# Keys and values of the second group's cross attention requested from ScalarE's queue, and a reordered state chain, in a one-core layer kernel

## The edit

Where the keys and values are asked for, and the order of the chain.

The second group's keys (KTB) and values (VV), 1 MB for the prompt tiles and 1 MB for the sample tile each, were asked for by SyncE among its weight blocks, after all output products. Now ScalarE asks for them: the prompt's keys at the fifth output product, the rest at the eighth; and each half has its own semaphore, so tiles 2 and 3 wait for the prompt's halves alone. In the chain all z products stand ahead of s1 of tile 2, s4n stands ahead of the next tile's s2, and s4 one product later. One gathered slot fewer is pulled ahead of a1 of tile 2 and one more ahead of a1 of tile 4 (they are one behind the other in the list), and the last two mo products (tiles 3 and 4) no longer release the held one-hot products (`gb`) or take slots; these are released at the turn of tile 2.

```diff
-        s += z[3:4] + cs(7) + i("gc", 0, 1, 2)
+        s += z[3:4] + cs(7) + z[4:6] + i("gc", 0)
         vca = lambda m: i("v", m) + [("ca", g, m)]
         oa = [("oa", 1, m) for m in range(4)]
-        s += [("s1", 2)] + z[4:5] + [("s2", 2)] + z[5:6] + i("gc", 3) + [("s2b", 2), ("s3", 2)] + i("gb", 0) + [("s3b", 2), ("s1", 3)] + i("gb", 1)
-        s += [("s2", 3), ("s4n", 2)] + i("gb", 2) + [("s4", 2)] + i("gb", 3) + [("s2b", 3), ("s3", 3)] + vca(0) + [("s3b", 3), ("s1", 4)] + vca(1)
-        s += [("s2", 4), ("s4n", 3)] + vca(2) + [("s4", 3)] + vca(3) + [("keep", g, "u"), ("s2b", 4), ("s3", 4)] + oa[0:1] + [("s3b", 4)] + oa[1:2]
+        s += [("s1", 2)] + i("gc", 1) + [("s2", 2)] + i("gc", 2, 3) + [("s2b", 2), ("s3", 2)] + i("gb", 0) + [("s3b", 2), ("s1", 3)] + i("gb", 1)
+        s += [("s4n", 2), ("s2", 3)] + i("gb", 2, 3) + [("s4", 2), ("s2b", 3), ("s3", 3)] + vca(0) + [("s3b", 3), ("s1", 4)] + vca(1)
+        s += [("s4n", 3), ("s2", 4)] + vca(2) + vca(3) + [("s4", 3), ("keep", g, "u"), ("s2b", 4), ("s3", 4)] + oa[0:1] + [("s3b", 4)] + oa[1:2]
...
-PULLED = {("a1", 2): 4, ("a1", 4): 4}
+PULLED = {("a1", 2): 3, ("a1", 4): 5}
+WITH_TURN = [("mo", 1, 3, t) for t in (3, NP)]
...
-        if w[0] in LONG:
+        if w[0] in LONG and w not in WITH_TURN or w == ("turn", 2, TG[1][0]):
             out += held
...
-                if i == BLOCK_AT[("w_mo", 0, 1)]:
-                    wait_job(sp, ("ox", 7))
-                    sp.wait_ge(outs, 16 * 5)
-                    sp.dma_start(KTB[:, 0], o["mk_t"]).then_inc(kb_in, 16)
-                    sp.dma_start(KTB[:, 1], a["cache_kt"]).then_inc(kb_in, 16)
-                if i == BLOCK_AT[("w_mo", BW, 1)]:
-                    sp.dma_start(VV[:, 0], o["mv"].rearrange("l b (t p) h d -> p (l b t) (h d)", p=P)).then_inc(vv_in, 16)
-                    sp.dma_start(VV[:, 1], a["cache_mem_v"].rearrange("l b (t p) h d -> p (l b t) (h d)", p=P)).then_inc(vv_in, 16)
...
-                    else:
-                        pe.wait_ge(kb_in, 32)
+                if g == 1:
+                    pe.wait_ge(kb_in[st], 16)
...
                 else:
-                    pe.wait_ge(vv_in, 32)
+                    pe.wait_ge(vv_in[st], 16)
...
                 wait_drained(act, ("ox", m))
                 act.activation(XTg[1][:, m, :], XF[:, m, :], ACT.Copy, scale=SMT[:, SM_LMEM + m:SM_LMEM + m + 1]).then_inc(gained, 1)
+                if m == 4:
+                    wait_job(act, ("yt", NP))
+                    act.wait_ge(kv_out, 16 * 2)
+                    act.dma_start(KTB[:, 0], o["mk_t"]).then_inc(kb_in[0], 16)
+                if m == 7:
+                    act.dma_start(VV[:, 0], o["mv"].rearrange("l b (t p) h d -> p (l b t) (h d)", p=P)).then_inc(vv_in[0], 16)
+                    act.dma_start(KTB[:, 1], a["cache_kt"]).then_inc(kb_in[1], 16)
+                    act.dma_start(VV[:, 1], a["cache_mem_v"].rearrange("l b (t p) h d -> p (l b t) (h d)", p=P)).then_inc(vv_in[1], 16)
```

More of the change, by code:

```diff
@@ L615, in build_program @@
         small_in, vec_in, mem_in, state_in = map(sem, "small_in vec_in mem_in state_in".split())
-        kb_in, vv_in, sk_in, gain_in = map(sem, "kb_in vv_in sk_in gain_in".split())
+        kb_in, vv_in = [sem(f"kb_in{st}") for st in range(2)], [sem(f"vv_in{st}") for st in range(2)]
+        sk_in, gain_in = sem("sk_in"), sem("gain_in")
         w_in = [sem(f"w_in{i}") for i in range(NW)]
@@ L626, in build_program @@
         hist_done, conv_done, silu_done, kept = sem("hist_done"), sem("conv_done"), sem("silu_done"), sem("kept")
-        oc_done, outs = sem("oc_done"), sem("outs")
+        oc_done, outs, kv_out = sem("oc_done"), sem("outs"), sem("kv_out")
         sp_nx, sp_e, sp_u, sp_l, ea_done, dta_done = map(sem, "sp_nx sp_e sp_u sp_l ea_done dta_done".split())
@@ L734, in _ @@
                     wait_drained(sp, ("kv", 0, 3, 1))
-                    sp.dma_start(o["mk_t"], KT0).then_inc(outs, 16)
+                    sp.dma_start(o["mk_t"], KT0).then_inc(kv_out, 16)
                 if i == BLOCK_AT[("w_pq", BW, 0)]:
                     wait_drained(sp, ("kv", 1, 3, 1))
-                    sp.dma_start(o["mv"].rearrange("l b (t p) h d -> p (l b t) (h d)", p=P), V0).then_inc(outs, 16)
+                    sp.dma_start(o["mv"].rearrange("l b (t p) h d -> p (l b t) (h d)", p=P), V0).then_inc(kv_out, 16)
                 if i == BLOCK_AT[("w_in", 1536, 1)]:
@@ L829, in _ @@
             sp.wait_ge(y_out, 16 * NT)
-            sp.wait_ge(outs, 16 * 5)
+            sp.wait_ge(outs, 16 * 3)
+            sp.wait_ge(kv_out, 16 * 2)
         @block.gpsimd
@@ L884, in fetch_v @@
                                         in_offset=bass.IndirectOffsetOnAxis(ap=IDX[:, n:n + 1], axis=0)).then_inc(va_in[s % RR], 16)
-            pool.wait_ge(outs, 16 * 2)
+            pool.wait_ge(kv_out, 16 * 2)
             for i in range(GSTEPS + 1):
@@ L1436, in sc @@
                 if (t, b4) == (0, 0):
-                    act.wait_ge(outs, 16)
+                    act.wait_ge(kv_out, 16)
                 if (t, b4) == (3, 2):
-                    act.wait_ge(outs, 16 * 5)
+                    act.wait_ge(outs, 16 * 3)
+                    act.wait_ge(kv_out, 16 * 2)
                 b = begin(("sc", t, b4))
@@ L2029, in w @@
                     dve.wait_ge(g_out, len(SMALL))
-                    dve.wait_ge(outs, 16 * 5)
+                    dve.wait_ge(outs, 16 * 3)
+                    dve.wait_ge(kv_out, 16 * 2)
                 wr, hr, far = WR[:, b % WRING, :], HR[:, b % HRING, :], NSP * CH_TOK
```

## What the kernel has to compute

```python
def token_mixer(xn, ...):
    g_b, g_c, v_in, z, xbc, dt = split(xn @ w_in)
    y_a = g_b * causal_dwconv(g_c * v_in, conv_a_w)
    xs, Bm, Cm = split(silu(causal_dwconv(xbc, conv_s_w) + conv_s_b))
    y = ssd_scan(xs, softplus(dt + dt_bias), -exp(a_log), Bm, Cm, h0) + d_skip * xs
    y_b = rmsnorm(y * silu(z), ssd_norm_w)
    return concat([y_a, y_b]) @ w_out
def cross_attn(xn, k, v, w_mq, w_mo):          # 4 heads, 256 memory tokens
    q = xn @ w_mq
    p = softmax(q @ k.T * MEM_HEAD_DIM ** -0.5)
    return (p @ v) @ w_mo
def peer(xn, w_pq, sub_keys, u_tab, v_tab):    # 8 heads, top 16 of 128 x 128 keys
    eidx, gate = top_experts(xn @ w_pq, sub_keys)
    hid = gelu(einsum('td,thkd->thk', xn, u_tab[eidx]))
    return einsum('thk,thkd->td', gate * hid, v_tab[eidx])
# x += token_mixer(rmsnorm(x)); x += cross_attn(rmsnorm(x)); x += peer(rmsnorm(x))
# prompt: k, v computed from the memory; sample: k, v from the caches
```

## Where the time went without the edit

| | |
|---|---|
| time, median of 3 runs (lowest to highest) | 1726.28 us (1723.15 to 1738.77) |
| time of the profiled execution, and its span | 1731.67 us, 1729.9 us |
| TensorE (PE) busy | 1636.9 us, 95% of the span |
| VectorE (DVE) busy | 1161.2 us, 67% |
| ScalarE (ACT) busy | 390.2 us, 23% |
| GpSimd (POOL) busy | 706.3 us, 41% |
| transferred | 553.80 MB, mean 320 GB/s |

### One profiled run, no edit

One profiled execution on the slowest core, in us unless ns is written; L12 is line 12 of the kernel. 1 busy time (PEld: TensorE's weight loads), 2 busy tenths in 40 slices (PEclk: granted clock), 3 DMA queues, 4 the chain that ended last, 5 costly groups with the idle time before them and its releaser, 6 DMA issues. The chain is left out here.

```text
span 1729.9 us, 19752 instructions
## 1 busy us (share of the span) xinstructions
PE 1636.9 (95%) x6930; PEld 1212.7 (70%) x6930; DVE 1161.2 (67%) x2583; ACT 390.2 (23%) x948; POOL 706.3 (41%) x603
## 2 busy tenths in 40 slices
PE   7999999999989688999899999999999999899997
PEld 6888888887767576778876666666666666566642
DVE  2352111889879688779969887676666666766675
ACT  2051122134323367526710002010000000000101
POOL 1000000224217288516676555454544555644641
PEclk9999999999999899999999999999999999999999
DMA  6534434786749799978999999999999999999996
GB/s 203 186 98 145 159 110 159 267 294 214 261 158 390 267 336 383 369 230 303 334 396 409 409 409 409 409 399 410 410 409 410 405 403 410 389 409 410 409 385 241
DMA packets 224482, 553.80 MB, mean 320 GB/s; under 512 B 15712, under 2 KB 112096, under 8 KB 223616
## 3 DMA queue, kind: packets, MB, share of 16 engines
q0 software_dynamic: 82944, 302.03, 45.2%
q1 hardware_dynamic: 118448, 238.87, 37.6%
q10 hardware_dynamic: 22992, 11.64, 2.3%
HBM read 535.40 MB, written 16.42 MB: 319 GB/s over the span
## 5 line engine op out<-in xcount | busy, mean ns | idle before, releaser
L876 POOL DMA_INDIRECT M<-in_u_tab,IDX x288 | 345.0, 1198 | 666.7 <-DVE PEER L1951 318.1
L883 POOL DMA_INDIRECT M<-in_v_tab,IDX x288 | 356.7, 1239 | 330.4 <-DVE X L1972 249.2
L1214 PE MATMUL PSB<-XN,M 128*128 128x256 f32 x2048 | 466.8, 382 | 8.9 <-ACT M L1464 6.6
L1214 PEld LDWEIGHTS PSB<-XN,M 128*128 128x128 f32 x2048 | 391.3, 192 | 109.7 <-issue 49.3
L1222 PE MATMUL PSB<-M,HST 128*128 128x512 f32 x1024 | 459.4, 594 | 4.8 <-DMA M<-in_v_tab 3.0
L1951 DVE CUSTOM_DVE_ANT_0 M<-M,XN 128x1024 f32<-128x1024 f32 x288 | 351.5, 1222 | 125.9 <-DMA M<-in_u_tab,IDX 125.4
L1972 DVE SCALAR_TENSOR_TENSOR X<-M,PEER,X 128x1024 f32<-128x1024 f32 x256 | 328.4, 1283 | 111.3 <-DMA M<-in_v_tab,IDX 108.0
L925 PE MATMUL PSB<-M 128*128 128x256 f32 (+1 forms) x1520 | 359.6, 396 | 7.6 <-DMA M<-in_w_in 3.2
L1222 PEld LDWEIGHTS PSB<-M,HST 128*128 128x128 f32 x1024 | 194.2, 190 | 208.0 <-issue 192.4
L925 PEld LDWEIGHTS PSB<-M 128*128 128x128 f32 x1520 | 290.1, 193 | 66.2 <-DVE M L1564 3.9
L1464 ACT ACTIVATE M<-PSB 128x256 f32<-128x256 f32 x128 | 48.4, 381 | 612.8 <-PE PSB L1214 606.2
(11 more groups left out here) (225 smaller groups left out, 1085.2 us busy)
## 6 DMA issues: line engine op xcount, KB each, us to landing
M<-in_u_blocks SPq DMA_DIRECT2D x128, 512.0 KB, 6.8
M<-in_v_tab SPq DMA_DIRECT2D x128, 512.0 KB, 6.8
M<-in_w_in SPq DMA_DIRECT2D x24, 1024.0 KB, 7.7
M<-in_w_pq SPq DMA_DIRECT2D x16, 1024.0 KB, 7.7
gate_spill<-M ACTq DMA_DIRECT2D x11, 1024.0 KB, 19.1
M<-gate_spill SPq DMA_DIRECT2D x16, 704.0 KB, 9.4
M<-in_w_out SPq DMA_DIRECT2D x8, 1024.0 KB, 5.3
M<-in_w_mq SPq DMA_DIRECT2D x8, 1024.0 KB, 7.7
```

Source lines behind the costliest of these rows:

```text
L876: pool.indirect_dma_start(out=UA[:, s % RR, :], out_offset=None, in_=utab, in_offset=bass.IndirectOffsetOnAxis(ap=IDX[:, n:n + 1], axis=0) ...
L883: pool.indirect_dma_start(out=VA[:, s % RR, :], out_offset=None, in_=vtab, in_offset=bass.IndirectOffsetOnAxis(ap=IDX[:, n:n + 1], axis=0) ...
L1214: last = pe.matmul(PSB[:, 4 + b % 2, 0:2 * P], UBLK[:, b % SR, c, :], XN[:, 1:3, c * P:(c + 1) * P], start=(c == 0), stop=(c == DC - 1))
```

## Forecast, written ahead of the run

TensorE was taken to set the pace; 5 us of state waits, 2 of weights, 4.8 at the values, about 1 from the slot and 1 to 2 at the turn: 14 at best, less 2, gave 1714 us (1703 to 1725).

## On the chip

Run time went up by 0.92%.

The changed kernel takes 1744.22 us (median of 12 runs, 1740.82 to 1749.57); the kernel before, run beside it, 1729.67 us (median of 12). The ratio is 1.0092, 95% interval 1.0075 to 1.0108: slower by 0.9%, some 16 us by the ratio (the medians differ by 14.6 us). The profiled execution has a span of 1747.6 us, 17.7 us more than that of before.

The account below looks back on a forecast made before the run.

Parts of the forecast that it names:

- That the earlier values compete with the gathers and cost 2 us: From 502 to 560 us: earlier values compete with gathers on nearly full DMA engines, VectorE may reach scores later; 2 us off.
- The way to a slower kernel that the prediction named: ScalarE's extra queue takes from the gathers, VectorE reaches scores 10 us or more late; about 1732 us; over 1% slower 0.05.
- That the requests may be moved forward at no price because a queue of its own carries them: Key and value requests: only implied; the prediction charged 2 us for competition with gathers and nothing for delayed query weights.
- That the values then land in time and the copied probabilities set the start, for 4.8 us and another 1 from a gathered slot moved: Ahead of tile 2's value products: prompt's values in time, copy becomes the limit, 4.8 us; one slot fewer, about 1 us.
- That chain and z products save 7 us: State chain and input products: 5 us of 7.4 us state waits and 2 us of a 3.2 us weight wait close.
- That the held one-hot products fill the turn and save 1 to 2 us: At the turn: held one-hot products may fill another 1 to 2 us of TensorE's breaks.
- That what is saved early lasts to the end: Later loop: it has the same work, so the rest of the saving should last to the end, 1714 us.

## Looking back

### Why the prediction was wrong

The kernel was predicted to become some 12 us faster (1714 us) and became some 16 us slower, by the ratio of 1.0092 to the kernel before. The main cause is where and when the keys and values are asked for. Asked for on ScalarE's own queue between the fifth and the last output product, 1 MB of keys runs beside the second query weight block of SyncE's queue and 3 MB beside the third and fourth. The DMA engines were full already (399 GB/s from 525 to 545 us before, 407 after), so SyncE's queue carried 1.55 MB in these 20 us instead of 3.07. The query products waited 15.2 us for their weights and ran slower after each wait, and from the first query product to the scores it took 54.4 us instead of 34.4. With the requests alone put back on SyncE's queue the kernel took 1728.91 us, 0.9994 of the kernel before; with the requests alone moved it was 0.95% slower; with all but the prompt's keys asked for 29 us later, on ScalarE's queue all the same, it was back at 1.0008.

Step by step:

- *That the earlier values compete with the gathers and cost 2 us.* This is the step that failed. The contention was seen (the DMA engines at 96% and VectorE busy 56.86 of 58 us), but the victim was taken to be the gathers and VectorE. The gathers fell behind for a while and made it up (9.77 MB from 514 to 558 us, 9.74 before). VectorE found its scores late: it waited 12.9 us for them, and 8.0 us already in the kernel before. The transfers in the same stretch that TensorE needs at once are the query weights, and no row on them was read. The term of 2 us measured 20 us between first query product and scores, of which 15.2 us are waits. The way to a slower kernel that the prediction named (1732 us) had the right queue and again the wrong victim.

- *That the requests may be moved forward at no price because a queue of its own carries them.* It was implied, not said. On SyncE's queue the keys and values stood behind the query weights, and that order was worth more than their early arrival. On a queue of their own they do not stand behind them any more.

- *That the values then land in time and the copied probabilities set the start, for 4.8 us and another 1 from a gathered slot moved.* Right, and a little under-sized: the value products wait 3.3 us for the copy instead of 8.1 us for the values, and scores to values takes 11.9 us instead of 19.6. Most of this needs no earlier request: with the requests back in their old place it takes 14.4 us, since the value products of the first prompt tile start at 570.9 us, when the prompt's values are there, and not at 575.0, when the sample's are.

- *That chain and z products save 7 us.* Over-sized: 1 us arrived. From the second group's first input products to its first query product it takes 172.2 us instead of 173.2 (the query products start 3.4 us earlier by the traces, but 2.4 of that were there before any changed step). The waits for the state output (7.4 us) and for the input weights (3.2 us) closed, but others grew: TensorE now arrives 4.6 us before VectorE's convolution instead of 1.8, and waits 2.0 us ahead of a state product, with no releaser named. Behind these two waits the clock was lower (0.54 for 7 us and 0.50 for 12.3), which took most of the rest.

- *That the held one-hot products fill the turn and save 1 to 2 us.* The 1 to 2 us came, and more was lost behind them. The turn is the step ahead of the last projections, in which the normalised tokens are transposed. Where the last two mo products no longer release held one-hot products, the last projections begin 1.2 us sooner after the value products (97.4 us against 98.6, with the requests put back in both). But the break itself did not close: 2.6 us of waits in and behind the transposes became one of 2.9 ahead of the first projection, and two one-hot products moved to behind it. There the products' spills end later and the next ones wait for the buffers (ScalarE 12.1 us in one piece, 1.9 us with the old release), and the stretch from the first projection to the block loop takes 100.5 us instead of 92.7.

- *That what is saved early lasts to the end.* In the main, it does. With requests and release both put back as they were, the block loop starts 9.9 us earlier than in the kernel before, 2.4 of which were there before any changed step, and the kernel takes 1719.80 us, 0.9963 of the kernel before, or 6.3 us less by the medians. Some 6.5 us of this were gained between scores and value products, and 1 us in the chain.

The gains as the prediction listed them add up to 13.8 to 14.8 us, not to 14 at best; that decides nothing.

How the 0.9% divides: the requests cost 1.0% where the new release stays (1.0092 against 0.9994), 1.2% where it is undone (1.0080 against 0.9963) and 0.95% with the old lists of steps. The release costs some 0.3% with the requests put back (0.9994 against 0.9963); with the requests moved, undoing it gave 0.1%, which is not clear of the noise. What is left, the chain, the split semaphores and the moved slot, gains 0.4% together; they were not tried apart. These shares are differences of the same ratios, so that they add up to 0.9% proves nothing by itself. The 0.3% rests on intervals that just overlap, and on the 7.8 us of its stretch in the traces.

The Trainium skill, on the page "DMA: Bandwidth & Descriptors", section "Queues, rings and completion order", says that each DMA engine takes turns between the queues for which it has work, a packet at a time. By that rule a third busy queue takes its turns from the other two. The traces agree as far as they go: with ScalarE's queue busy the gathers went from 4.89 to 3.43 MB and SyncE's queue from 3.07 to 1.55 MB in 20 us; single turns are not to be seen in them, and the packets that the profile counts were not equal (949 of the gathers, 688 of ScalarE, 1417 of SyncE). By size, a packet of ScalarE's queue was 4.6 KB there and one of SyncE's 1.1 KB; whether the weights lost for their small packets was not tried. The section "Issuing engines are not separate DMA queues" of the same page says that requests from several engines end on the same DMA engines and interleave there; 399 against 407 GB/s agrees.

### What to carry to other kernels

Where the DMA engines are as full as here (399 GB/s before the change), a request's place in a queue was its rank, and moved to a queue of its own it came ahead of what waited in the old one: the third weight block landed 35.9 us after it was asked for instead of 15.0. Before such a move, list what lands in that stretch and who needs it first, the weights of the very next products above all. A wait that two transfers share is better split first; with the requests put back the two halves landed 4.2 us apart, and the split let the products go that much sooner. Work held back to fill a break must be followed to its last buffer: here 1.2 us were gained ahead of the last projections and 7.8 lost behind them, at spills. And a start time in a trace is compared from the last point that both kernels share: 2.4 of the 3.4 us at the query products were there before any changed step.

### What the runs showed of the hardware beyond expectation

A wait can cost TensorE more than its length. In the kernel after, TensorE waited 4.56 us ahead of 481.71 us; in the stretch behind it (columns as in the stretches above):

```profile
481.70:494.00 12.30, 12.29 (x37) 8.52 (x38) 6.87 (x15) 2.06 (x4) 0.00 (x0) 0.50 0.01 2
```

The granted clock is 0.50, the lower of the two levels, 1.2 GHz, with TensorE busy throughout. The first eight output matmul records there took 4.21 us against 2.21 at full clock in the kernel before, the next state product 1.91 against 1.08. Even the wait of 1.97 us ahead of 431.98 us was followed by 7 us at a mean clock of 0.54:

```profile
432.00:439.00 7.00, 7.00 (x32) 6.53 (x33) 6.20 (x11) 0.00 (x0) 0.94 (x1) 0.54 0.94 341
```

The same state product (L1024, 16 records) took 3.06 us there and 1.89 in the kernel before, with no wait directly ahead of it. But the length of a wait did not set its price. In the kernel before, a wait of 1.96 us ahead of 452.93 us was followed by a granted clock of 1.00 up to 466 us, one of 1.79 us ahead of 491.04 by 1.00 up to 495, and the longest, 5.45 us ahead of 481.41, by 0.65 from 482 to 488. What decides it, no run here shows.

Between 400 us and the first query product TensorE's waits fell from 12.8 us (7.4 for the state output, 3.2 for input weights, 1.8 and 0.4 for VectorE) to 6.9 (4.6, 2.0 and 0.4). Of these 5.9 us 1 arrived at the query products; the other 4.9 went into the same products running slower, at a mean granted clock of 0.91 instead of 0.96 from 400 to 440 us and of 0.77 instead of 0.89 from 470 to 500.
